# Recurrence gates from 64-row matmuls in the two row halves of TensorE

### What is the reference?

```python
SEQ, D_MODEL, D_RNN = 4096, 1024, 512
N_RNN_BLOCKS, RNN_BLOCK = 8, 64

def rg_lru(u, w_rg, b_rg, w_ig, b_ig, lam):
    B, S, _ = u.shape
    f32 = jnp.float32
    uf = u.astype(f32)
    ub = uf.reshape(B, S, N_RNN_BLOCKS, RNN_BLOCK)
    r = jax.nn.sigmoid(jnp.einsum('bsnc,ncd->bsnd', ub, w_rg.astype(f32)).reshape(B, S, D_RNN) + b_rg.astype(f32))
    i = jax.nn.sigmoid(jnp.einsum('bsnc,ncd->bsnd', ub, w_ig.astype(f32)).reshape(B, S, D_RNN) + b_ig.astype(f32))
    log_a = -LRU_C * r * jax.nn.softplus(-lam.astype(f32))
    a = jnp.exp(log_a)
    gated = jnp.sqrt(-jnp.expm1(2.0 * log_a)) * (i * uf)
    ...
    _, h = lax.associative_scan(combine, (a, gated), axis=1)
    return h

def reference(...):
    h = x
    ...
        u = rms_norm(h, norm1_g[l])
        proj = u @ w_in[l]
        xr, yr, q, k, v = jnp.split(proj, SPLITS, axis=-1)
        xc = causal_depthwise_conv(xr, conv_w[l], conv_b[l])
        rnn = rg_lru(xc, w_rg[l], b_rg[l], w_ig[l], b_ig[l], lru_lambda[l])
        rnn = (rnn * jax.nn.gelu(yr.astype(jnp.float32))).astype(h.dtype)
        att = sliding_window_attention(q, k, v, attn_sinks[l]).astype(h.dtype)
        mix = jnp.concatenate([rms_norm(rnn, rnn_out_g[l]), rms_norm(att, attn_out_g[l])], axis=-1)
        h = h + mix @ w_out[l]
        ...
```

### What does the change do?

Each half of the chunk (one head, 64 rows) gets one matmul whose 64 x 128 weights hold both gates of that head; the two matmuls stand in the two row halves of the array, and the second one's output goes to a part of the PSUM tile of the scores. In the first half's output the first 64 partitions are gate `r` and the last 64 gate `i`; in the second half's it is the other way round, so that `r` is always on the partitions of its head. ScalarE takes each output in two instructions of 64 partitions, four for a chunk in place of two of 128, and the `i` instructions write to the other 64 partitions than they read. The zero fill of the weights goes; the bias `big` is loaded with its halves swapped, in two transfers. In TensorE's order gate 2 comes ahead of the second `transpose_p`, and gate 3, which stood behind the transposes of the next tokens, between the two halves of projection 13; ScalarE's `take_gates(g, 3)` moves up with it.

```diff
@@ -145,7 +145,7 @@
         pT = sb("pT", [P, HEADS, P])
         bT = sb("bT", [P, G, TOK])
         bias = sb("bias", [P, 2, HEADS, P])
-        wg = sb("wg", [P, RC, 2, P])
+        wg = sb("wg", [P, RC, P])
         ident = sb("ident", [P, P])
         g1 = sb("g1", [P, D])
         cw, cb = sb("cw", [P, CONV, RC]), sb("cb", [P, RC])
@@ -174,6 +174,10 @@
             if m < 2 + G:
                 return Q0 + (m - 2) * P
             return (m - 2 - G) * P
+
+        def gates_of(half):
+
+            return (gt[:, 0], sc[:, 0:2].rearrange("p a n -> p (a n)"))[half]
 
         def w_cols(w, k, m):
             return w[:, k, chunk_at(m):chunk_at(m) + P]
@@ -215,7 +219,7 @@
         a_stored, b_stored = sig("a_stored", 1, 1, 16), sig("b_stored", 1, 1, 16)
         step = Chain(ctx, nc, "dve_step", 4 * TJ + 3 * RC + 11)
 
-        NCONST, CONST_STEPS, IOTA_STEPS = 5 + CONV + 4, 10, 5
+        NCONST, CONST_STEPS, IOTA_STEPS = 6 + CONV + 4, 9, 5
         x_tiles = x.rearrange("(t p) n -> t p n", p=P)
         mix_rows = mixT.rearrange("c p t -> p c t")
         block = ctx.enter_context(nc.Block())
@@ -277,10 +281,13 @@
             pool.wait_ge(const_ready.sem, 5)
             for t in (xr, kT, vT, carry):
                 pool.memset(t[:], 0.0).then_inc(const_ready.sem, 1)
-            pool.memset(wg[:], 0.0).then_inc(const_ready.sem, 1)
-            for dst, src in ((lam, lru_lambda), (cb, conv_b), (brg, b_rg), (big, b_ig)):
+            for dst, src in ((lam, lru_lambda), (cb, conv_b), (brg, b_rg)):
                 pool.dma_start(dst[:], src[0].rearrange("(c p) -> p c", p=P),
                             allow_slow_non_contiguous=True).then_inc(consts_in.sem, 16)
+            for half in range(2):
+                pool.dma_start(big[64 * (1 - half):64 * (1 - half) + 64, :],
+                               b_ig[0].rearrange("(c h p) -> h p c", h=2, p=64)[half],
+                               allow_slow_non_contiguous=True).then_inc(consts_in.sem, 16)
             pool.dma_start(sink[:], attn_sinks[0].partition_broadcast(P)).then_inc(consts_in.sem, 16)
             for k in range(CONV):
                 pool.dma_start(cw[:, k, :], conv_w[0, k].rearrange("(c p) -> p c", p=P),
@@ -288,7 +295,8 @@
             pool.wait_ge(const_ready.sem, CONST_STEPS)
             for s, w in enumerate((w_rg, w_ig)):
                 for half in range(2):
-                    pool.dma_start(wg[64 * half:64 * half + 64, :, s, 64 * half:64 * half + 64],
+                    at = 64 * (s ^ half)
+                    pool.dma_start(wg[64 * half:64 * half + 64, :, at:at + 64],
                                 w[0].rearrange("(c h) i o -> h i c o", h=2)[half]).then_inc(consts_in.sem, 16)
 
         @block.tensor
@@ -299,14 +307,15 @@
                     ins = pe.transpose((tp, sc)[j][:, k], xt[:, j, k * P:(k + 1) * P], ident[:])
                 u_transposed.by(ins)
 
-            def project(g, m):
+            def project(g, m, k0=0, k1=KD):
                 if isinstance(g, int):
                     w_lo_done.wait(pe, 0, m + 1)
                 proj_taken.wait(pe, g, m - 1)
-                for k in range(KD):
+                for k in range(k0, k1):
                     ins = product3(pe, bank[m % 2][:, 0:TOK], w_cols(w_hi, k, m), w_cols(w_lo, k, m),
                                    u_hi[:, k], u_lo[:, k], k == 0, k == KD - 1)
-                projected.by(ins)
+                if k1 == KD:
+                    projected.by(ins)
 
             def transpose_v(g):
                 proj_taken.wait(pe, g, 1)
@@ -343,8 +352,9 @@
             def gate(g, c):
                 conv_done.wait(pe, g, c + 1)
                 gates_taken.wait(pe, g, c)
-                for s in range(2):
-                    ins = pe.matmul(gt[:, s], wg[:, c, s], xc[:, c], start=True, stop=True)
+                for half in range(2):
+                    rows = slice(64 * half, 64 * half + 64)
+                    ins = pe.matmul(gates_of(half), wg[rows, c], xc[rows, c], start=True, stop=True)
                 gated.by(ins)
 
             pe.wait_ge(const_ready.sem, CONST_STEPS)
@@ -370,19 +380,21 @@
                 project(g, 10)
                 v_taken.wait(pe, g, 1)
                 transpose_p(g, 0)
+                scores_taken.wait(pe, g, 2)
                 gate(g, 0)
                 project(g, 11)
                 attend(g, 0)
                 gate(g, 1)
                 project(g, 12)
+                gate(g, 2)
                 transpose_p(g, 1)
-                gate(g, 2)
-                project(g, 13)
+                project(g, 13, 0, KD // 2)
+                gate(g, 3)
+                project(g, 13, KD // 2, KD)
                 p_taken.wait(pe, g, 2)
                 transpose_u(g, 0)
-                scores_taken.wait(pe, g, 2)
+                gates_taken.wait(pe, g, RC)
                 transpose_u(g, 1)
-                gate(g, 3)
                 attend(g, 1)
 
             group(0)
@@ -442,8 +454,12 @@
 
             def take_gates(g, c):
                 gated.wait(a, g, c + 1)
-                a.activation(rr[:, c], gt[:, 0], ACT.Tanh, bias=brg[:, c:c + 1], scale=0.5)
-                gates_taken.by(a.activation(ig[:, c], gt[:, 1], ACT.Tanh, bias=big[:, c:c + 1], scale=0.5))
+                for half in range(2):
+                    same, other = slice(64 * half, 64 * half + 64), slice(64 * (1 - half), 64 * (1 - half) + 64)
+                    a.activation(rr[same, c], gates_of(half)[same], ACT.Tanh, bias=brg[same, c:c + 1], scale=0.5)
+                    ins = a.activation(ig[same, c], gates_of(half)[other], ACT.Tanh, bias=big[other, c:c + 1],
+                                       scale=0.5)
+                gates_taken.by(ins)
 
             def gelu_tanh(g):
                 gelu_poly.wait(a, g, 1)
@@ -511,9 +527,9 @@
                 take_o(g, 0)
                 take_gates(g, 1)
                 take(g, 12, yg[:, 2])
+                take_gates(g, 2)
                 take_p(g, 1)
-                take_gates(g, 2)
-
+                take_gates(g, 3)
                 a.activation(kT[:, 0:CHUNK], kT[:, TOK:], ACT.Copy)
                 a.activation(vT[:, 0:CHUNK], vT[:, TOK:], ACT.Copy)
                 take(g, 13, yg[:, 3])
@@ -521,7 +537,6 @@
                     take_hi(g, j)
                 proj_taken.wait(a, g, NCH)
                 gelu_sq.by(a.activation(t1[:], yg[:], ACT.Square))
-                take_gates(g, 3)
                 take_o(g, 1)
                 decay(g)
 
```

### What does the profiler show before the change?

The page is one execution under the profiler, slowest core; times in us unless marked ns, Lnnn a source line. Parts: engine busy times, 40 slices in busy tenths (PEclk is TensorE's granted clock), DMA queues, the critical chain, the costliest instruction groups (busy, mean ns, idle before and its releaser), DMA issues. The chain is left out here.

```text
span 2474.9 us, 48786 instructions
## 1 busy us (share of the span) xinstructions
PE 2157.8 (87%) x13933; PEld 1878.7 (76%) x13934; DVE 1421.4 (57%) x2640; ACT 1289.7 (52%) x2477; POOL 959.7 (39%) x824
## 2 busy tenths in 40 slices
PE   5999999999999948999999708999979899998860
PEld 5999999999999946888888607777767777776750
DVE  6665566665556646776776635565645455554621
ACT  4565665555665544555555405565546455554621
POOL 2000000000000011443343337888778878887753
PEclk9999999999999978999999959999999999999985
DMA  7111111110111126434443337788897888889742
GB/s 166 35 34 34 50 43 42 34 34 34 34 59 34 42 73 188 152 138 144 148 149 141 114 119 193 196 211 210 237 288 195 253 247 225 211 226 277 210 103 75
DMA packets 265453, 334.03 MB, mean 135 GB/s; under 512 B 83761, under 2 KB 210737, under 8 KB 265330
## 3 DMA queue, kind: packets, MB, share of 16 engines
q1 hardware_dynamic: 209874, 219.84, 27.4%
q0 software_dynamic: 55472, 113.21, 19.2%
HBM read 262.76 MB, written 147.21 MB: 166 GB/s over the span
## 5 line engine op out<-in xcount | busy, mean ns | idle before, releaser
L110 PE MATMUL proj<-u_hi,w_lo 128*128 128x256 f32 x1792 | 524.4, 293 | 28.7 <-DVE u_lo L550 12.3
L111 PE MATMUL proj<-u_lo,w_hi 128*128 128x256 f32 x1792 | 508.5, 284 | 0.0
L112 PE MATMUL proj<-u_hi,w_hi 128*128 128x256 f32 x1792 | 508.4, 284 | 0.0
L110 PEld LDWEIGHTS proj<-u_hi,w_lo 128*128 128x128 f32 x1792 | 345.0, 193 | 46.5 <-issue 39.6
L840 POOL MEMSET unused<- 128x660 int32 x1 | 0.6, 647 | 901.8 <-POOLq L118 901.8
L111 PEld LDWEIGHTS proj<-u_lo,w_hi 128*128 128x128 f32 x1792 | 345.3, 193 | 1.2
L112 PEld LDWEIGHTS proj<-u_hi,w_hi 128*128 128x128 f32 x1792 | 345.1, 193 | 0.0
L110 PE MATMUL gu<-gu_hi,x_lo 128*128 (+1 forms) x680 | 277.6, 408 | 8.6 <-DVE gu_lo L1740 6.9
L112 PE MATMUL gu<-gu_hi,x_hi 128*128 (+1 forms) x680 | 270.6, 398 | 0.0
L111 PE MATMUL gu<-gu_lo,x_hi 128*128 (+1 forms) x680 | 269.8, 397 | 0.0
L1522 POOL DMA_INDIRECT h_rows<-ys,slot x87 | 186.0, 2137 | 39.2 <-issue 26.6
(11 more groups left out here) (340 smaller groups left out, 5120.3 us busy)
## 6 DMA issues: line engine op xcount, KB each, us to landing
gu_raw<-in_w_gate SPq DMA_DIRECT2D x32, 1024.0 KB
gu_raw<-in_w_up SPq DMA_DIRECT2D x32, 1024.0 KB
dn_raw<-in_w_down SPq DMA_DIRECT2D x32, 1024.0 KB
xt<-in_x SPq DMA_DIRECT2D x34, 512.0 KB, 4.5
mt<-mixT SPq DMA_DIRECT2D x34, 512.0 KB, 4.3
x_tile<-in_x SPq DMA_DIRECT2D x34, 512.0 KB, 5.0
h_rows<-h_tile SPq DMA_DIRECT2D x32, 512.0 KB, 4.1
u_rows<-u_tile SPq DMA_DIRECT2D x32, 512.0 KB, 2.7
```

Of the source, the lines that this page charges most:

```text
L110: pe.matmul(out, w_lo, x_hi, start=first, stop=False)
L111: pe.matmul(out, w_hi, x_lo, start=False, stop=False)
L112: return pe.matmul(out, w_hi, x_hi, start=False, stop=last)
```

### How fast was the old version?

| | |
|---|---|
| time, median of 3 runs | 2477.0 us (2474.97 to 2477.08) |
| profiled execution | 2476.6 us, span 2474.9 us |
| PE busy over the span | 2157.8 us (87%), 13,933 matmuls |
| ACT busy over the span | 1289.7 us (52%), 2,477 instructions |
| DVE busy over the span | 1421.4 us (57%), 2,640 instructions |

### Did it help?

The edit cost 0.71% of the run time.

The change took the kernel from 2477.04 us to 2494.98 us (medians of 4 runs each), a ratio of 1.0071 with a 95% interval of 1.0054 to 1.0089: 17.9 us more, where 5 were forecast.

The account below looks back on a forecast made before the run. TensorE was taken to set the pace in the first stage's sixteen groups; -0.15 - 0.15 + 0.71, less a tenth, gave 0.3 us a group, some 5 us in all: 2482 us, range 2468 to 2492.

Parts of the forecast that it names:

- the two row halves run side by side: Score matmuls on TensorE: four tiles at once would take 0.86 us, they held it 1.14, so tiles run side by side.
- a gate pair then holds TensorE for 0.71 us in place of 0.86: First-stage gates on TensorE: a pair in two row halves takes about 0.43 + 0.28 = 0.71 us, 0.15 less.
- The 0.28 us for going into and out of the split array: Score matmuls on TensorE: 1.14 us held against 0.86 for four tiles at once; switching costs some 0.28 us.
- a tenth is saved around the first attention, where a switch is already paid: First attention in each group: a tenth comes off the loss of about 0.4 us, leaving 0.3 us a group.
- gate 3 was free behind the transposes and costs its whole time in front of them: Behind the transposes of x TensorE waits for u_lo anyway; between the last projection's halves gate 3 costs its whole 0.71 us.
- ScalarE's four takes only eat gate 0's gain: Four takes 0.36 us apart last to about 560.4; gate 1, started at 560.37, waits, eating gate 0's 0.15 us.
- The other side of the range: Switches free, ScalarE holding nobody up: three gates lose 0.43 us, the moved one adds 0.43; 0.86 us less a group, 2463 us.

### Why was the prediction wrong?

The forecast was 2482 us, 5 us slower, from 0.3 us a group; measured were 2494.98 us, 17.9 slower, and 1.08 us a group. The direction was right, and so were the two costs that it named. One of them, ScalarE's four takes, was put at next to nothing and was over half of the loss; and the time that a split gate pair holds TensorE was put too low.

**The main cause.** Two costs of nearly one size. Gate 3's move from behind the transposes of the next tokens, where TensorE waits anyway, onto TensorE's path: the kernel before with that alone took 2490.83 us against 2478.14, and 54.62 us a group against 53.77. ScalarE's four takes (instructions that read a gate out of PSUM) in place of two, for which gate 1's matmuls wait: the changed kernel with gate 1's outputs in free PSUM, so that it need not wait, took 54.27 us a group against 54.85, and 2486.86 us against 2476.79 of the kernel before. With both undone it took 2477.27 us against the same 2476.79, no difference that shows.

**That the two row halves run side by side: right.** Their matmuls start 0.01 us apart (620.52 and 620.53).

**That a gate pair then holds TensorE for 0.71 us in place of 0.86: too low among whole-array operations.** Gate 3, between the halves of a projection, holds it for 0.83 us (from 632.51, where the projection ahead of it would have gone on, to 633.34, where the one behind it would have begun, one step of 0.12 before 633.46). Gate 0 gains 0.03 us and not 0.15. Gate 2 gains 0.14, of which the transposes behind it give back 0.06. The 0.28 us for going into and out of the split array was read from the score matmuls, counted from their own start at 547.77. The projection matmul ahead of them is this one:

```profile
547.56 0.28 PE L112 MATMUL proj<-u_hi,w_hi 128*128 128x256 f32 x1
```

They start 0.21 us after it, where a step is 0.12, so another 0.09 belongs to the switch, and 0.43 + 0.37 = 0.80 would have been the sum. The same 0.09 stands ahead of gates 2 and 3 (629.31 to 629.52, 632.39 to 632.60). The Trainium skill (TensorEngine Tiling (Array Packing), Tiling Modes) says that tiles work in parallel and that changing the tiling mode drains the array. The trace agrees as far as it goes: the pair takes less than 0.86 us and far more than the 0.43 of two passes side by side; it shows the time that is lost, not the drain itself.

**That a tenth is saved around the first attention, where a switch is already paid: borne out.** Gate 1, behind the attention product in 128*64 tiles, held TensorE for 0.96 us before (614.14 to 615.22 less a step) and holds it for 0.73 after (625.83 to 626.68 less a step). That is 0.23 us, where 0.15 + 0.10 were forecast. The saved switch shows in the kernel before: the whole pair costs 0.10 us more behind the tiles than the 0.86 of gate 0 behind whole-array transposes. With the matmuls alone changed, the 0.29 us a group were nearly all gate 1's.

**That gate 3 was free behind the transposes and costs its whole time in front of them: right in kind, its size too low.** 0.71 us were forecast and 0.83 measured; with whole matmuls the move alone cost 0.85. From the last matmul of projection 12 to the transposes of x it was 4.72 us (564.09 to 568.81) and is 5.47 (629.31 to 634.78): 0.75 more, with gate 2's gain inside. With four takes the old place is not quite free either: gate 3 put back there cost some 0.25 us at the next group's projection 2.

**That ScalarE's four takes only eat gate 0's gain: the step that failed.** The prediction took the four to follow each other after 0.36 us, like the two of before, and so to end at about the time when gate 1 started anyway. They follow after 0.48 us, as each of them reads or writes other partitions than the one ahead of it. Gate 0's takes last 1.94 us in place of 0.71, and gate 1 starts 1.61 us after the attention product in place of 1.02. The forecast had gate 0 and the wait behind it at zero together (-0.15 and +0.15); they came to -0.03 and +0.59, which is 0.56 us of the 0.78 that were missing from a group. The rest, some 0.2 us, is the split pair that was sized too low, at gates 2 and 3.

The sum as it came out, for one group: gate 0 -0.03, gate 1's wait +0.59, gate 1 -0.23, gates 2 and 3 together +0.75: 1.08 us.

**The other side of the range** (2463 us by 0.86 us less a group, were switching free and ScalarE no hindrance) had no part in it: even with the matmuls alone changed a group became only 0.29 us shorter.

### What carries over to other kernels?

A smaller operation is worth what it frees on the path at its place: gate 3 was free where it stood, and moving it cost 0.85 us a group, three times what splitting all the gates saves (0.29). When a change cuts one reader's instruction in two, work out when the last piece ends and who waits for its buffer; ScalarE, busy two thirds of the time, was the engine that TensorE waited for. When the price of a switch is read from a trace, count from the operation ahead and to the one behind: 0.09 us of it stood in front of the first matmul of the new shape. A wait that only protects a PSUM tile can be taken away with another free tile, and doing so alone (0.58 us a group here) is also the cleanest test of whether it matters.

### What did the runs show of the hardware?

ScalarE instructions of 256 elements last 0.46 to 0.47 us on 64 partitions as on 128, so half the partitions save no time. Those that stay on the same partitions start 0.35 to 0.38 us apart and so overlap by about 0.1 us; in the takes of gates looked at, one that reads or writes from another first partition than the instruction ahead started only when that had ended, 0.47 to 0.50 us later. Four takes on their own halves took 1.68 us (two changes of partition, the one to the next take included), four that also cross took 1.94.

The Trainium skill (ScalarE: Activation LUTs, What ACT_TABLE_LOAD costs) has back-to-back instructions overlap by about 93 ns; the takes of before agree (0.46 us long, 0.36 apart), those of after don't overlap. For VectorE it describes such a hold: an instruction whose operand starts in another quadrant of partitions than the last one's waits until all earlier ones have finished (VectorE: DVE Perf Modes, Two Vector instructions with no wait between them). On ScalarE these runs show the same pattern in every pair of takes looked at; that it is the same rule there is not shown, and no other first partitions than 0 and 64 occur.

A pair of 64-row matmuls of 256 columns, in place of a pair of 128 x 128, saves 0.03 us between operations of the whole array (0.83 us against 0.86) and 0.23 us behind one in 128*64 tiles (0.73 against 0.96).
